# The mean's column sum moved behind the gate's second group in the attention branch of two mixer layers

### What is the reference?

```python
def layer_norm(x, g, b):
    mu = jnp.mean(xf, axis=-1, keepdims=True)
    var = jnp.mean(jnp.square(xf - mu), axis=-1, keepdims=True)
    y = (xf - mu) * lax.rsqrt(var + EPS)
    ...
def mixer_merge(...):
    a_out = attn @ w_attn_o
    g_out = chunk_spatial_gate(gu, gv, gmlp_ws, gmlp_bs) @ w_gmlp_o
    c_out = conformer_conv(...)      # conv, layer_norm, silu, @ w_conv_o
    gates = jax.nn.sigmoid(p[..., GATE_OFF:])
    ...
    return (ga * a_out + gg * g_out + gc * c_out) @ w_out
```

### Which lines change?

The gate products of a group are issued ahead of the call of `between`, which only the attention branch passes (`feature_sum("mu")`), in front of its second group. The programs of the other engines are as they were.

```diff
                 def branch(br, src, ready, between=None, after_gate=None):
                     for g in range(2):
+                        features(CH["gate", br, l, g], 2, hx, N, (L, "gate", br), 4 * g)
                         if g and between:
                             between()
-                        features(CH["gate", br, l, g], 2, hx, N, (L, "gate", br), 4 * g)
                         if g == 0 and after_gate:
                             after_gate()
                         features(CH["out", br, l, g], 2, lambda k: src[:, k, 0:N], N, (L, "out", br), 4 * g,
                                  ready=None if g else ready)
```

### What does the profiler show before the change?

The page is one execution under the profiler, slowest core; times in us unless marked ns, Lnnn a source line. Parts: engine busy times, 40 slices in busy tenths (PEclk is TensorE's granted clock), DMA queues, the critical chain, the costliest instruction groups (busy, mean ns, idle before and its releaser), DMA issues.

```text
span 2827.6 us, 39102 instructions
## 1 busy us (share of the span) xinstructions
PE 2709.1 (96%) x15450; PEld 1925.8 (68%) x15450; DVE 1361.8 (48%) x2993; ACT 482.8 (17%) x1024; POOL 105.8 (4%) x139
## 2 busy tenths in 40 slices
PE   7989999999999998999999999999999999989998
PEld 3565567666755643777544877586998866676997
DVE  5765214554312112000103578746766679565666
ACT  1221102232011011111010111411211121411211
POOL 0000000000000000000001000011000000021000
PEclk9989999999999999999999999999999999999999
DMA  9557899999999998999999544135445534046442
GB/s 378 223 233 308 331 395 410 419 395 388 416 419 364 416 409 350 398 405 417 418 416 372 188 160 149 60 138 201 171 163 192 223 149 149 30 172 220 158 167 90
DMA packets 114119, 781.80 MB, mean 276 GB/s; under 512 B 13968, under 2 KB 16272, under 8 KB 22800
## 3 DMA queue, kind: packets, MB, share of 16 engines
q1 hardware_dynamic: 98496, 724.61, 64.3%
q0 software_dynamic: 7888, 41.83, 4.0%
q10 hardware_dynamic: 7552, 12.83, 1.2%
HBM read 770.94 MB, written 8.27 MB: 276 GB/s over the span
## 4 chain that ended last, share of the span: by engine, by line
PE 85%; DVE 9%; DMA 2%; ACT 2%; issue 2%; POOL 0%; SPq 0%; DVEq 0%; ACTq 0%; POOLq 0%
PE ps L792 16%; PE ps L1045 13%; PE ps L1170 8%; PE ps L1041 7%; PE ps L1583 6%; PE ps L1589 6%; PE ps L804 5%; PE ps L1145 5%; PE ps L1359 4%; PE ps L1555 2%; DVE area L2560 2%; PE ps L1435 2%; PE ps L833 1%; PE ps L865 1%; PE ps L1230 1%
## 5 line engine op out<-in xcount | busy, mean ns | idle before, releaser
L792 PE MATMUL ps<-area,ring 128*128 128x256 f32 x2368 | 519.0, 382 | 1.4 <-ACT area L3286 1.1
L792 PEld LDWEIGHTS ps<-area,ring 128*128 128x128 f32 x2368 | 452.9, 192 | 65.8 <-ACT area L3286 1.5
L1045 PE MATMUL ps<-area,ring 128*128 128x256 f32 x1408 | 313.0, 380 | 0.9 <-DMA ring<-stream 0.9
L1045 PEld LDWEIGHTS ps<-area,ring 128*128 128x128 f32 x1408 | 264.2, 190 | 43.0 <-issue 8.7
L1170 PE MATMUL ps<-ring,area 128*64 128x512 f32 x936 | 209.6, 600 | 0.0
L2560 DVE SCALAR_TENSOR_TENSOR area<-area,cols 128x256 f32<-128x256 f32 x480 | 198.7, 478 | 1.1
L804 PE MATMUL ps<-ring,area 128*128 128x512 f32 x448 | 193.9, 593 | 0.0
L1041 PE MATMUL ps<-ring,area 128*128 128x256 f32 x864 | 191.6, 380 | 1.7 <-issue 1.7
L1041 PEld LDWEIGHTS ps<-ring,area 128*128 128x128 f32 x864 | 162.2, 190 | 26.5 <-issue 5.0
L1145 PE MATMUL ps<-ring,area 128*32 128x256 f32 x2656 | 156.6, 384 | 8.6 <-ACT area L3200 6.1
L1170 PEld LDWEIGHTS ps<-ring,area 128*64 128x64 f32 x936 | 65.9, 138 | 136.8 <-issue 136.0
(11 more groups left out here) (442 smaller groups left out, 3158.1 us busy)
## 6 DMA issues: line engine op xcount, KB each, us to landing
ring<-stream SPq DMA_DIRECT2D x624, 1024.0 KB, 9.4
area<-stream SPq DMA_DIRECT2D x42, 1024.0 KB, 11.2
area<-modulation SPq DMA_DIRECT2D x16, 1536.0 KB, 7.2
area<-shared_modulation POOLq DMA_DIRECT2D x24, 1024.0 KB, 7.3
area<-stream POOLq DMA_DIRECT2D x4, 1024.0 KB, 14.8
expert_rows<-area ACTq DMA_DIRECT2D x32, 128.0 KB, 7.2
area<-gain_rows POOLq DMA_DIRECT2D x4, 512.0 KB, 4.0
expert_rows<-area ACTq DMA_DIRECT2D x60, 32.0 KB, 6.0
```

The source lines that it names most:

```text
L792: i = mm(ps[:, b, 0:n], w[:, k % 4, j * P:(j + 1) * P], rhs(k), start=(k == 0), stop=(k == 4 * kgs - 1))
L1045: ins = mm(ps[:, b, j * SEQ:(j + 1) * SEQ], w[:, k, j * P:(j + 1) * P], src, start=(k == 0), stop=(k == KD - 1))
```

### How long did it take before?

| | |
|---|---|
| time, median of 3 runs | 2832.05 us (2826.75 to 2834.4) |
| profiled execution: time, span | 2829.38 us, 2827.6 us |
| TensorE busy | 2709.1 us, 96% |
| VectorE, ScalarE, GpSimd busy | 1361.8, 482.8, 105.8 us |
| chain that ended last | TensorE 85%, VectorE 9%, DMA 2%, ScalarE 2% |
| granted TensorE clock, mean | 0.981 |

### Faster or slower?

The edit hardly moved the run time (+0.25%).

| | before | changed |
|---|---|---|
| time, median of 16 runs each | 2834.08 us (2826.75 to 2840.4) | 2841.09 us (2833.15 to 2844.87) |
| ratio | | 1.0025 (95% interval 1.0016 to 1.0033) |
| profiled execution: span | 2827.6 us | 2836.2 us |
| TensorE busy | 2709.1 us | 2713.7 us |
| granted TensorE clock, mean | 0.981 | 0.979 |

The changed kernel is slower by 0.25%, 7 us. TensorE's order is the only thing that differs between the programs.

A forecast was written before the change was run, and what follows sets the result against it. The prediction took the stretch to be bound by TensorE; layer 0 at +7.7 - 1.8 + 2.3 = +8.2 us and layer 1 at +7.7 - 6.0 - 0.5 = +1.2 us gave +9.4 on 2832.05, so 2841.5 us, range 2835 to 2849.

The forecast's parts named there:

- The removed wait: TensorE's wait for GpSimd's partial sums ahead of the mean's sum goes: 1.80 us in layer 0, 6.01 us in layer 1.
- The variance's sum: Behind the output group in the attention branch: should not wait, as the squares end before the output group starts.
- The length of the pause: Behind the moved mean's sum, TensorE stands about 7.7 us in each layer before the output products.
- The clock: Products behind the pause: lowered clock newly costs 2.3 us in layer 0; layer 1 pays this already.
- The sum: Both layers' terms added: layer 0 +8.2 us, layer 1 +1.2 us, together +9.4 us on 2832.05.
- The likeliest class given: Whole kernel: slower by over 0.3%, chance 0.57; within 0.3% had 0.40 and faster 0.03.
- The forecast's own way to a smaller loss: Both layers: longer pauses cost no clock, layer 1 gets its 2.3 us back; +4.8 us, 2837 us, within 0.3%.

### Why was the prediction right in its mechanism and too large in its sum?

**The main cause.** Moving the sum behind the gate's second group makes TensorE idle for 5.64 us in each of two layers, and its products behind the pause run 2.7 us slower. The sum starts a chain (VectorE subtracts the mean from eight tiles, ScalarE squares them), and ScalarE's fixed order puts the sigmoids of gate tiles 4 to 7 behind the squares. With the sum ahead of the gate's second group, 13.9 us of gate products covered the chain. With the sum behind that group, the next output product needs a PSUM bank that the first of these sigmoids empties. With the sigmoids put ahead of the squares, nothing else altered in the changed kernel, both pauses vanished and the kernel took 2827.98 us, 0.18% less than before (interval 0.04 to 0.31%; 29 runs of before taken for it have a median of 2832.71 us), where the change alone takes 0.25% more than its own 16 runs of before. The loss is small because layer 1 is nearly even: the change also removed a wait of 6.01 us there, and only 1.80 us in layer 0.

**The removed wait** was read rightly: GpSimd's partial sums were waited for 1.80 us in layer 0 and 6.01 us in layer 1 before, and the moved sum waits for nothing in either. The variance's sum does not wait either, as forecast.

**The length of the pause** was the term that was mis-sized: forecast 7.7 us, measured 5.64 in both layers. The forecast took the time from the sum to the first sigmoid, 7.8 us in layer 0 and 8.8 in layer 1, from the kernel before. (By its own working the 8.8 give a pause of about 8.1 us and not 7.7.) In layer 0 of that kernel GpSimd's additions for the branches lay beside the first subtraction, which took 2.31 us. These are the two rows of the kernel before, from its timeline (start, duration):

```profile
1866.54 0.74 POOL L3475 TENSOR_TENSOR area<-area 128x256 f32<-128x256 f32 x1
1866.62 2.31 DVE L2717 TENSOR_TENSOR area<-area 128x256 f32<-128x256 f32 x1
```

Three such additions followed one another without a gap, up to 1868.6, and the subtraction that began beside the first ended at 1868.9. In the changed kernel they were over long before the sum: its first five subtractions take 0.42 us each, the last three 0.95 us, beside GpSimd's additions of the squares, and from sum to sigmoid it is 5.82 us. In layer 1 the same contention looked different. Before, GpSimd was busy from 2500.20 us to the end of the chain, no subtraction was held for long, but all were slow; these are the eight before and the eight of the changed kernel in layer 0 (shortest, median and longest in ns):

```profile
L2717 DVE TENSOR_TENSOR area<-area x8: 669/946/948, 2499.9 to 2505.7; 128x256 f32<-128x256 f32 x8
L2717 DVE TENSOR_TENSOR area<-area x8: 417/422/950, 1882.0 to 1885.4; 128x256 f32<-128x256 f32 x8
```

The eight took 6.26 and 6.75 us before, in layer 0 and layer 1, and take 4.37 in the changed kernel in both: 1.9 and 2.4 us of the 2.0 and 3.0 us by which the way from the sum to the sigmoid is shorter. The rest in layer 1 is its sum, no longer at the lowered clock. When two additions were put beside the subtractions of the changed kernel again, in one run, the subtractions took 6.14 us and the pause grew from 5.64 to 7.41 us, both by 1.77. The move thus also took the chain out of a collision, and a duration copied from the old place carried the old neighbours with it. The Trainium skill, page "GPSIMD Engine Reference", section "Specifications", says that GpSimd shares its SBUF interfaces with VectorE and contends with VectorE instructions that have two inputs in SBUF. The trace agrees: these subtractions have two, and one took 2.31 us beside GpSimd against 0.42 us without.

**The clock** was right in kind and a little small. Forecast was a new loss of 2.3 us in layer 0 and an unchanged one in layer 1; in layer 1 the 128 products behind the wait had taken 30.05 us before, 2.3 more than in layer 0. Now 64 instructions behind the pause took 16.73 and 16.64 us against 13.98 undisturbed, a loss of 2.7 us each, with a granted clock of 0.50 for 4.83 us behind layer 0's pause. With the pause filled by 13 products that nobody reads, the output group started as late, but its products took 14.08 us at a clock of 1.00. The Trainium skill, page "TensorE: Matmul & The Clock Gate", section "What's actually happening", tells of two states of the array's clock, a half and the whole of 2.4 GHz. The measured 0.50 and 1.00 agree; the pause itself shows 0.87, which is read here as a mean over both.

**The sum.** Layer 0 was forecast at +8.2 us and its stretch grew by 6.53. Layer 1 was forecast at +1.2 us and shrank by 0.52. Both misses are the shorter pause, 2.1 us each, with 0.4 us of clock against it. With the measured terms (in layer 1 also 0.56 us off the sum itself) they come to 5.64 - 1.80 + 2.75 = +6.59 us and 5.64 - 6.01 - 0.56 + 0.40 = -0.53 us, which is what the stretches show. A third term was not forecast: behind layer 1, TensorE had waited 0.99 us for VectorE's modulation rows, and this wait is gone, so that the part of the kernel behind the stretch is 1.05 us shorter. VectorE starts the last of these rows 120.7 us after the stretch's first product instead of 122.3; that its shorter subtractions bring this about is likely and was not shown. All this makes +5.0 us against the forecast +9.4. With the change in layer 0 alone the kernel took 2839.3 us, 0.30% over its runs of before (0.19 to 0.42%). Half the loss would be 0.12%, so layer 0 carries it; in the traces layer 1 adds nothing.

**The number.** The predicted 2841.5 us stands beside 2841.09, but not because the sum was that good. The median of before went from 2832.05 us over 3 runs to 2834.08 over 16, and the timed difference is 7 us (4.5 to 9.4) where 9.4 was forecast. The likeliest class given, slower by more than 0.3% with a chance of 0.57, was not met by the middle of the interval, 0.25%; the interval reaches to 0.33%. The forecast's own way to a smaller loss, that the pauses cost no clock and the time comes to 2837 us, did not happen; it was the pause that was shorter.

**What stays open.** The traces place 5.0 us in what the change touches, the timing says 7, and the three other kernels that were timed more than once also lie 0.06 to 0.12% above what their traces' stretches and the parts behind them give: all four to the same side. The two sets of runs of the kernel before differ by 1.4 us themselves (2834.08 and 2832.71). The parts ahead of the touched stretches, the same in every program, differ by up to 4.8 us between traces. Whether the 2 us are such chance or a small effect elsewhere was not tried.

### What carries over to other kernels?

Moving an operation out of the way of its inputs moves its consumers too: follow the chain that it starts through the fixed orders of the other engines to the next buffer that its own engine needs, and count how much work of its own still covers that chain. A wait that is traded in this way costs twice where TensorE stands idle, once its length and once the slow products behind it; here 5.64 + 2.7 us for a wait of 1.80 in layer 0. Where the wait given up was 6.01 us and had cost clock too, the trade was even. The cure was to change the order of the engine that TensorE waits for along with the sum, sigmoids ahead of squares. And before a duration from a trace is used as a term of a forecast, look at what ran beside it and whether that will still be there.

### What did the runs show of the hardware that was not expected?

- The loss behind a pause did not grow with its length. Behind 1.80 us of idleness nothing was lost, behind 3.04 us 1.7 us (43.39 against 41.71 us for 192 instructions), behind 5.64 us 2.7 us, and behind 7.41 us only 2.2 and 1.7 us (64 instructions in 16.16 and 15.68 us against 13.98). The windows show where the rest went. By an estimate from their granted clocks, with 0.50 and 1.00 as the only levels, the low level took the last 1.5 us of the 5.64 us pause and 5.3 us behind it, but 2.5 us of the 7.41 us pause and 4.2 us behind it: with the longer pause, more of the slow time passed while TensorE stood anyway. In the 3.04 us wait the clock was still 1.00 and fell only behind it, to a mean of 0.70 over 5.60 us.
- GpSimd slowed VectorE's subtractions of 128x256, which read two inputs in SBUF, in two ways. One took 2.31 us instead of 0.42 beside three GpSimd additions of 0.73 us that followed one another without a gap, as if it had to wait them all out. In layer 1, also beside gapless additions, no subtraction took more than 0.95 us and seven of eight took 0.94 or more. What decides between the two was not tried.
